# Branch C through the product of its weights, samples' v with features on partitions, and another cut of the last projection

**Profile.** The page is one execution under the profiler, slowest core; times in us unless marked ns, Lnnn a source line. Parts: engine busy times, 40 slices in busy tenths (PEclk is TensorE's granted clock), DMA queues, the critical chain, the costliest instruction groups (busy, mean ns, idle before and its releaser), DMA issues.

```text
span 2385.3 us, 43749 instructions; the slowest of 8 cores (2381.8 to 2385.5 us)
## 1 busy us (share of the span) xinstructions
PE 2315.5 (97%) x14172; PEld 1291.4 (54%) x14172; DVE 1638.3 (69%) x3303; ACT 844.0 (35%) x1576; POOL 111.8 (5%) x203
## 2 busy tenths in 40 slices
PE   2999999999999999999999999999999999999996
PEld 1444446666644445666654444566664444466664
DVE  4675676866767667776677667776676756767776
ACT  3343233433324324343233333343333432334333
POOL 0000000000000000000000000000000000000001
PEclk6999999999999999999999999999999999999998
DMA  9964465754454355565444546455444433445452
GB/s 224 177 112 73 85 124 94 105 94 81 84 101 86 71 88 95 93 104 91 79 85 85 93 81 113 74 91 99 87 85 78 76 73 74 91 83 69 90 113 81
DMA packets 54412, 225.56 MB, mean 95 GB/s; under 512 B 14960, under 2 KB 22000, under 8 KB 30896
## 3 DMA queue, kind: packets, MB, share of 16 engines
q0 software_dynamic: 26928, 192.43, 47.4%
q1 hardware_dynamic: 27264, 30.35, 4.3%
HBM read 405.14 MB, written 12.00 MB: 175 GB/s over the span
## 4 chain that ended last, share of the span: by engine, by line
PE 94%; DMA 3%; DVE 2%; issue 1%; SPq 0%; ACT 0%; DVEq 0%; ACTq 0%; POOLq 0%
PE bk L530 64%; PE bk L680 14%; PE bk L698 9%; PE bk L580 5%; DMA sb_xT<-wa 2%; PE side L544 1%; PE bk L629 1%; PE bk L643 1%; DMA sb_slot<-wm 0%; DMA sb_slot<-wa 0%; DVE sb_nwb L877 0%; DVE sb_nwb L876 0%; DVE sb_rstd L878 0%; DVE sb_xT L927 0%; DVE sb_xT L1219 0%
## 5 line engine op out<-in xcount | busy, mean ns | idle before, releaser
L530 PE MATMUL bk<-sb_hT,sb_slot 128*128 128x512 bf16 (+2 forms) x8960 | 1658.6, 338 | 1.3 <-DVE sb_tmp L882 0.7
L530 PEld LDWEIGHTS bk<-sb_hT,sb_slot 128*128 128x128 bf16 x8960 | 872.8, 98 | 687.6 <-issue 5.9
L833 ACT ACTIVATE sb_tmp<-bk 128x512 f32<-128x512 f32 (+2 forms) x480 | 247.0, 515 | 695.3 <-PE bk L530 631.9
L1168 DVE SCALAR_TENSOR_TENSOR sb_tmp<-sb_tmp,bk 128x512 f32<-128x512 f32 (+2 forms) x480 | 277.4, 583 | 298.8 <-PE bk L680 257.0
L698 PE MATMUL bk<-sb_mg,sb_slot 128*128 128x512 bf16 (+2 forms) x1280 | 226.1, 338 | 1.1 <-DVE sb_msb L890 1.1
L698 PEld LDWEIGHTS bk<-sb_mg,sb_slot 128*128 128x128 bf16 x1280 | 125.1, 98 | 99.8 <-issue 1.3
L1261 POOL DMA_DIRECT2D sb_slot<-wm x160 | 85.7, 536 | 1933.3 <-PE bk L530 1402.7
L787 ACT ACTIVATE sb_tmp<-sb_zbuf,sb_colsT 128x512 f32<-128x512 f32 (+2 forms) x80 | 58.2, 728 | 227.6 <-DVE sb_zbuf L1027 227.6
L680 PE MATMUL bk<-sb_yA,sb_slot 128*128 128x384 bf16 (+2 forms) x640 | 137.8, 338 | 0.0
L680 PE MATMUL bk<-sb_yC,sb_slot 128*128 128x384 bf16 (+2 forms) x640 | 137.8, 338 | 0.0
L680 PE MATMUL bk<-sb_yB,sb_slot 128*128 128x384 bf16 (+2 forms) x640 | 137.8, 338 | 0.0
(11 more groups left out here) (124 smaller groups left out, 1652.5 us busy)
## 6 DMA issues: line engine op xcount, KB each, us to landing
sb_slot<-wm POOLq DMA_DIRECT2D x160, 1024.0 KB, 10.1
sb_slot<-wa POOLq DMA_DIRECT2D x22, 1024.0 KB, 9.4
sb_xT<-xp SPq DMA_DIRECT2D x2, 2048.0 KB, 13.1
sb_xT<-wa SPq DMA_DIRECT2D x2, 2048.0 KB, 31.4
yp<-sb_xT SPq DMA_DIRECT2D x4, 1024.0 KB, 10.0
sb_xT<-xp SPq DMA_DIRECT2D x2, 1536.0 KB, 29.4
yp<-sb_xT SPq DMA_DIRECT2D x4, 768.0 KB, 3.5
sb_lnv<-lnv SPq DMA_DIRECT2D x8, 256.0 KB, 13.2
```

The costliest lines, as they stand in the source:

```text
L530: ins = e.matmul(bk, weights(kc), self.hT[:, kc, c0:c0 + wd], start=kc == 0, stop=kc == KC - 1)
L833: e.activation(out=gt[:, 0:n], in_=got("bank", "p_gt", *k)[:, 0:n], func=AF.Tanh, scale=0.5).then_inc(S["gt"], 1)
L1168: e.scalar_tensor_tensor(out=gt[:, 0:n], in0=gt[:, 0:n], scalar=1.0, in1=got("bank", "p_br", *k)[:, 0:n], op0=ALU.add, op1=ALU.mult).then_ ...
```

**Old kernel.**

| what | value |
|---|---|
| median time | 2390.66 us |
| profiled execution: time, span | 2387.11 us, 2385.5 us |
| TensorE busy | 2315.5 us (97%) |
| VectorE busy | 1638.3 us (69%) |
| ScalarE busy | 844.0 us (35%) |
| weight load on TensorE, mean of one (it overlaps the matmuls) | 98 ns |
| GpSimd, four final products of 128x384 | 3.85 us |
| chain that ended last, share of TensorE | 94% |

**Reference program.**

```python
h = _rmsnorm(x, norm_g) * (1 + scale) + shift
p = h @ w_in
a_b, a_c, a_h, a_g, b_u, b_v, b_g, c_x, c_g, m_a, m_b, m_c = jnp.split(p, IN_SPLITS, axis=-1)
...
v = _layernorm(jax.nn.gelu(b_v), lnv_g, lnv_b)
...
pm, pool_new = _multiscale_pool(c_x, pool_prev, start)      # trailing means over 2, 4, 8, 16 rows, less c_x
y_c = jnp.einsum('ntgi,gio->ntgo', pm.reshape(N, T, POOL_GROUPS, POOL_GROUP_DIM), pool_w)
y_c = (y_c.reshape(N, T, BRANCH_W) + pool_b) * pool_scale * jax.nn.silu(c_g)
merged = (jax.nn.sigmoid(m_a) * (y_a @ w_branch[0]) + jax.nn.sigmoid(m_b) * (y_b @ w_branch[1])
          + jax.nn.sigmoid(m_c) * (y_c @ w_branch[2]))
x = x + gate * (merged @ w_out)
```

**Change tried.** Branch C projects h by `w_cx @ pool_w`, which is made once a layer: during branch A of the first half, TensorE multiplies the transposed `w_cx` (a new weight tile, `T_CXT`) with `pool_w` in 128 matmuls of 128 columns over the four layers, and ScalarE copies the product into `cxw`. What is pooled is then the projected row itself, and the separate projection of the pooled rows goes. The last 15 rows and the samples' c_x, which are outputs, are made by 32 matmuls of 31 columns in each layer (`p_cs`), the samples' pooled states by four of 16. Group 0, with a window of two, is one subtraction of neighbouring rows; its factor of one half goes into the scale. The samples' v comes from 32 matmuls of 16 columns in each layer, features on partitions, with its sums over features by one fp32 matmul with ones, and its norm in small VectorE steps during branch A of the second half. In the last half of the last layer the output projection is cut into tiles of 512, 368 and 144 columns (160 with the samples for the norm), and the samples' part is one group of 64 matmuls of 16 columns. GpSimd multiplies the whole of the second tile in the final norm. The load of v's first weights waits for the second modulation tile instead of the fourth.

```diff
+LAST_TILES = ((0, 512, 512), (512, 368, 368), (880, 144 + NS, 144))
 def on_gpsimd(ti, kc):
-    return ti == 0 or (ti == 1 and kc < KC // 2)
+    return ti < 2
+def folds(h, m, ti):
+    return range(4 * m + 2 * ti - 8, 4 * m + 2 * ti - 6) if h == 0 and m >= 2 else ()
 ...
 # TensorE: samples' v
+                if h == 1:
+                    bk = bank("p_vs", l)
+                    for m in range(4):
+                        for kc in range(KC):
+                            c = kc * 512 + m * 128
+                            ins = e.matmul(bk[:, m * NS:(m + 1) * NS], w[:, c:c + 128], self.hT[:, kc, HALF:HW], start=kc == 0, stop=kc == KC - 1)
 ...
+                            e.matmul(bk[:, 0:8 * NS], self.onesF[:, :], self.vS[:, :, :, :].rearrange("p q a b -> p (q a b)"), start=True, stop=True).then_inc(S["p_vq"], 1)
 # TensorE: product of the weights, in branch A of the first half
+                        for i in folds(h, m, ti):
+                            wt = slot("m", l, h, T_CXT)
+                            bk = bank("p_f", l, i)
+                            for q in range(4):
+                                ins = e.matmul(bk[:, q * 128:(q + 1) * 128], wt[:, (4 * i + q) * 128:(4 * i + q + 1) * 128], self.pwb[:, i // 2, :], start=True, stop=True)
 ...
-                    for m in range(4):
-                        ins = e.transpose(bk[:, m * NS:(m + 1) * NS], self.vS[:, m * 128:(m + 1) * 128], self.ident[:, :])
+                    for g in range(4):
+                        e.matmul(bk[:, g * NS:(g + 1) * NS], self.pwb[:, g, :], self.SpB[:, g, :], start=True, stop=True)
+                    for g in range(4):
+                        o = 4 * NS + g * (15 + NS)
+                        ins = project(bk[:, o:o + 15 + NS], lambda kc: w[:, (kc * 4 + g) * 128:(kc * 4 + g + 1) * 128], HALF - 15, 15 + NS)
 # TensorE: branch C
-                            project(bk[:, 0:n], lambda kc: w[:, (kc * 4 + g) * 128:(kc * 4 + g + 1) * 128], c0, n).then_inc(S["p_cx"], 1)
+                            project(bk[:, 0:n], lambda kc: self.cxw[:, (g * 8 + kc) * 128:(g * 8 + kc + 1) * 128], c0, n).then_inc(S["p_cx"], 1)
 ...
-                            e.matmul(bk[:, 0:n], self.pwb[:, l * 4 + g - 1, :], got("pm", "pm", *k)[:, 0:n], start=True, stop=True).then_inc(S["p_yc"], 1)
 # TensorE: last projection
+                    if n > n_p:
+                        bk = bank("p_ws")
+                        for j in range(KC):
+                            for kc in range(KC):
+                                b = j % 4 * 8 + kc
+                                ins = e.matmul(bk[:, j * NS:(j + 1) * NS], w[:, b * 128:(b + 1) * 128], self.mg[:, kc, HALF:HW], start=kc == 0, stop=kc == KC - 1)
 # VectorE: group 0
+                            if g == 0:
+                                e.tensor_tensor(out=s[:, head:n_p], in0=cx[:, 15 + c0 + head:15 + c0 + n_p], in1=cx[:, 16 + c0 + head:16 + c0 + n_p], op=ALU.subtract).then_inc(S["pm"], 1)
+                                continue
 # VectorE: end
-                for kc in range(KC):
-                    if not on_gpsimd(last - 1, kc):
-                        final(1, last - 1, kc)
 # GpSimd: loads
             if k == ("m", 0, 0, T_V):
+                e.wait_ge(*self.landed("a", 0, 1))
+            if k == ("m", 0, 0, T_A):
                 e.wait_ge(S["wq_in3"], 16)
```

More of the change, by code:

```diff
@@ L27 @@
 POOL_WIN = (2, 4, 8, 16)
-RINGS = {"bank": 7, "side": 1, "tmp": 10, "pm": 8, "sq": 4, "small": 2}
+RINGS = {"bank": 7, "side": 1, "tmp": 10, "sq": 4, "small": 2}
 TILES = (((0, 512, 512), (512, 512, 512)), ((0, 384, 384), (384, 384, 384), (768, 256 + NS, 256)))
+LAST_TILES = ((0, 512, 512), (512, 368, 368), (880, 144 + NS, 144))
 O_BA = 0
@@ L54 @@
 T_WO = 18
-NT_MAIN = 20
+T_CXT = 20
+NT_MAIN = 21
 NT_ADA = 6
@@ L61, in blocks_of @@
 def blocks_of(h):
-    return [(b, 128, b * 128) for b in range(8)] + ([(8, NS, HALF)] if h == 1 else [])
+    return [(b, 128, b * 128) for b in range(8)]
 def batches_of(h):
@@ L228, in unit @@
             mark("v_n", l, h, bi)
+        if h == 1:
+            group("p_vs", (l,), ("vs_ge", l), (f,))
+            marks(("vs_ge", "vs_sq"), l)
         for m in range(4):
@@ L240, in unit @@
                 marks(("a_si", "a_ah", "a_z", "a_cv", "a_c1", "a_c0", "a_ab", "ya"), *k)
+                if (h, m, ti) == (1, 2, 0):
+                    group("p_vq", (l,), ("vs_st", l, 8), ring="side")
+                    marks(("vs_st", "v_full"), l, 8)
+                for i in folds(h, m, ti):
+                    group("p_f", (l, i), ("fold", l, i), (use("m", l, h, T_CXT),))
+                    mark("fold", l, i)
             mark("zc", l, h, m)
+            if h == 0 and m == 3:
+                mark("prep", l)
             if m == 1:
@@ L250, in unit @@
         if h == 1:
-            group("p_vt", (l,), ("mix", l), ring="side")
-            mark("mix", l)
+            group("p_cs", (l,), ("cso", l), (use("m", l, h, T_CX),), ring="side")
+            mark("cso", l)
         for g in range(5):
             if g < 4:
-                f = use("m", l, h, T_CX)
                 for ti in range(len(tiles)):
                     k = (l, h, g, ti)
-                    group("p_cx", k, ("cx",) + k, (f,))
+                    group("p_cx", k, ("cx",) + k)
                     mark("cx", *k)
[L260 to L263, removed]
+                    self.tmp("sc", k, ("yc",) + k)
+                    marks(("sc", "pm") if g else ("pm",), *k)
+                if h == 0:
+                    mark("cxo", l, g)
             if g:
@@ L334, in unit @@
             return
-        for ti in range(len(tiles)):
+        for ti in range(len(LAST_TILES)):
+            if ti == last:
+                group("p_ws", (), ("xs",), (use("m", l, h, T_WO), use("m", l, h, T_WO + 1)))
+                mark("xs")
             for j in range(KC):
@@ L735, in square @@
                 e.wait_ge(*at("xw", l - 1, h, kc, ti))
+                if (l, h) == (nl, 1) and n > n_p:
+                    e.wait_ge(*at("xs"))
             else:
@@ L787, in act @@
                         e.activation(out=acc[:, 0:n_p], in_=self.zbuf[m % 2][:, 2 + c0:2 + c0 + n_p], func=AF.Identity, bias=cb, scale=w2).then_inc(S["a_cv"], 1)
+                        for i in folds(h, m, ti):
+                            e.wait_ge(*at("p_f", l, i))
+                            e.activation(out=self.cxw[:, i * 512:(i + 1) * 512], in_=got("bank", "p_f", l, i)[:, :], func=AF.Copy).then_inc(S["fold"], 1)
                 for g in range(5):
@@ L1007, in dve, with samples_v @@
                         if h == 1 and blk >= 7:
-                            o = self.v7 if blk == 7 else self.vS
-                            e.tensor_scalar(out=o[0:rows, :], in0=g[0:rows, :], scalar1=mv[0:rows, i, 0:1], scalar2=y[0:rows, i:i + 1], op0=ALU.subtract, op1=ALU.mult)
+                            e.tensor_scalar(out=self.v7[0:rows, :], in0=g[0:rows, :], scalar1=mv[0:rows, i, 0:1], scalar2=y[0:rows, i:i + 1], op0=ALU.subtract, op1=ALU.mult)
                     e.memset(sm[0:1, 60:61], 0.0).then_inc(S["v_n"], 1)
+                def samples_v(piece):
+                    tmp = self.hs[:, :, :].rearrange("p a b -> p (a b)")
+                    mean, x, y, t = tmp[:, 0:NS], tmp[:, NS:2 * NS], tmp[:, 2 * NS:3 * NS], tmp[:, 3 * NS:4 * NS]
+                    v = self.vS[:, 0, :, :]
+                    row = lambda a: a.unsqueeze(1).broadcast_to([128, 4, NS])
+                    feature = lambda off: self.colsT[:, off + l * 4:off + l * 4 + 4].unsqueeze(2).broadcast_to([128, 4, NS])
+                    if piece == 0:
+                        e.wait_ge(*at("p_vq", l))
+                        sums = got("side", "p_vq", l)[:, 0:8 * NS].rearrange("p (q a b) -> p q b a", q=2, a=4)
+                        e.tensor_reduce(out=tmp[:, 0:2 * NS].rearrange("p (q b) -> p q b", q=2), in_=sums, axis=AX.X, op=ALU.add).then_inc(S["vs_st"], 1)
+                        e.wait_ge(*at("vs_st", l, 8))
+                        step(e.tensor_scalar(out=tmp[:, 0:2 * NS], in0=tmp[:, 0:2 * NS], scalar1=1.0 / W, scalar2=None, op0=ALU.mult), "d_samp")
+                        step(e.tensor_tensor(out=t, in0=mean, in1=mean, op=ALU.mult), "d_samp")
+                    if piece == 1:
+                        step(e.scalar_tensor_tensor(out=x, in0=x, scalar=EPS, in1=t, op0=ALU.add, op1=ALU.subtract), "d_samp")
+                        guess(x, y, t, "d_samp")
+                        step(newton(x, y, t, "d_samp"), "d_samp")
+                    if piece == 2:
+                        step(newton(x, y, t, "d_samp"), "d_samp")
+                    if piece == 3:
+                        step(e.tensor_tensor(out=v, in0=v, in1=row(mean), op=ALU.subtract), "d_samp")
+                        step(e.tensor_tensor(out=v, in0=v, in1=row(y), op=ALU.mult), "d_samp")
+                        step(e.tensor_tensor(out=v, in0=v, in1=feature(O_VG), op=ALU.mult), "d_samp")
```

(91 more changed lines are left out.)

137 lines of the change are left out of this document (67 added, 70 removed).

**Forecast.** TensorE, busy 97% of the span, was taken to bound the kernel, idle almost only at the start and end. Sum: 2390.7 - 6.5 (columns) - 5.5 (end) - 4 (start) = 2375 us, range 2366 to 2383.

**Effect.** Slower: a run takes 1.4% more time than it did.

The changed kernel takes 2423.5 us (2423.47 and 2423.52) where the kernel before took 2390.73 us: the ratio is 1.0135, with a 95% interval of 1.0118 to 1.0152. It is slower by 32.8 us.

A forecast was written before the change was run, and what follows sets the result against it.

The forecast's parts named there:

- the end: Last projection and final norm: regrouped samples, smaller last tile and GpSimd products beside VectorE's work save 5.5 us.
- the start: TensorE's 8.0 us wait for v's first weights: asking for them earlier saves half, 4 us.
- TensorE's columns: Pooling projection, v and output projection: 22 us of columns and transposes go, small matmuls come, net about 6.5 us less.
- the two ends: First microseconds and end of the kernel, where TensorE's idle time almost wholly lies: 4 us and 5.5 us less.
- The reading of 379 ns: A single 512-column matmul shows 379 ns, mostly overlapping its neighbours; about 0.43 ns a column was counted instead.
- The slow case: Small matmuls can't hide 98 ns weight loads: 400 cost up to 30 us more, time 2405 us; slower had chance 0.04.

**Why the prediction was wrong.**

The prediction was 2375 us, faster by 16 us; the kernel became slower by 32.8 us, 2423.5 us against 2390.7 us. On one core the span grew by 31.5 us, 47.5 us away from the forecast; 37.4 us of that are the first point below, 8.4 us the end and 2.4 us the start.

- **Main cause, which no term of the sum held.** The sum was TensorE's columns and the two ends, on the reading that TensorE, busy 97% of the span, waits nowhere in between. That held for the kernel before and not for the changed one. The change keeps the pooled rows of branch C in tiles of the common ring of ten until the final product. In the second halves, with three tiles to a group, the gate of a group then gets the place of its own group's pooled rows. ScalarE's gate waits for a VectorE product that waits for an earlier gate and for the pooling of the next group. Until a gate is made, its projection holds its bank of PSUM, and TensorE runs out of banks at the head of the mixing (the matmuls that mix v's rows, right behind branch C). The four mixing stages of the second halves took 166.17 us instead of 128.77 us, 37.4 us more. With the gates in four tiles of their own, and all operations the same, they took 133.10 us and the kernel 2386.14 us, level with the 2386.61 us of the kernel before in the same runs. With two tiles for the gates, so that a group waits for itself again, the kernel took 2406.01 us in a single execution. The cause is shown. Level is still not 16 us faster: what else is missing lies at the end and at the start.
- **TensorE's columns: right.** 6.5 us less were expected from the pooling's projection and v's 16-row block, which go, against the small matmuls that come. The stages of v, A and C of all halves fell by 6.4 us (818.53 to 812.16 us): the first halves gained nothing, since the product of the weights costs what the pooling's projection did, and the second halves gained 6.7 us. In the three variants that were run later the same stages fell by 7.5 to 8.6 us, so the size was right, and the agreement to 0.1 us is luck. The reading of 379 ns for a single matmul as mostly overlap was sound.
- **The slow case that was named, 2405 us if small matmuls can't hide their weight loads of 98 ns: not seen.** 128 matmuls of 31 columns took 3.8 us, 30 ns each, with a weight load of their own each. The kernel did become slower, but for the reason above, which the prediction did not name. The Trainium skill, "TensorE: Matmul & The Clock Gate", section "Wait — 56ns, not 53.3ns?", has a floor of about 25 ns from start to start of small matmuls; the trace agrees with 30 ns or less.
- **The end: wrong in sign.** 5.5 us less were expected, with GpSimd's eight products of the second tile "side by side" with VectorE's work and free; the end grew by 2.9 us. They are not free: VectorE's 368-column root operations, which are the chain there, took 1.41 us instead of 0.54 us while GpSimd multiplied. In the kernel before, GpSimd multiplied for 11.6 us at the end (7.71 and 3.85 us) and was done when these operations came, which took 0.56 us each; after the change it multiplied for 18.4 us (10.73 us for the first tile, which grew from 384 to 512 columns, and 7.62 us for the second), and the operations fell beside it. With GpSimd's products cut to 16 columns the end took 50.97 us instead of 58.08 us, which is 4.5 us below the kernel before. So the other steps at the end together gave 4.5 us of the 5.5 us that were expected, and GpSimd's products took 7.1 us; what the smaller last tile gave by itself was not measured.
- **The start: less than half of what was expected.** TensorE had waited 8.0 us for v's weights, and half of it, 4 us, was counted as gain; 1.6 us came (57.39 to 55.76 us). On this core v's weights were now there in time, but TensorE waited 6.6 us for h. h had not been much earlier in the kernel before: the ScalarE operations that end it started at 53.22 us there and at 52.94 us after the change; by estimate it was ready 0.28 us later than the 55.76 us of after, at about 56.0 us. So of the 8.0 us only about the last 1.4 us were a wait for the weights alone. On two other cores of the same die the wait was still one for the weights (6.2 and 8.3 us).

**What to carry to other kernels.**

When a change gives a tile in a shared ring a longer life, count the ring's places in order of taking: if an operation takes the place of a tile that is freed only by what depends on the operation's own group, a loop of engines forms that no sum of busy time shows. Look at the widest form of the stage (three tiles here; with two nothing was lost), and look in the trace for an engine that waits for a consumer instead of its producer. Work put on GpSimd beside a chain of VectorE is to be priced by what it does to that chain. And a wait that ends with one thing may hide another that ends shortly before it: the gain is the distance between the two, not the length of the wait.

**What the runs showed of the hardware.**

- VectorE paid for GpSimd's work, and GpSimd hardly for VectorE's. Eight GpSimd products of 512 columns took 10.73 us, 1.34 us each, and VectorE's operations on 368 columns with two inputs in SBUF took 1.41 to 1.42 us beside them instead of 0.54 us, about the length of one product; beside products of 368 columns (7.63 us, 0.95 us each) its operations on 160 columns took 0.89 to 0.90 us instead of 0.33 us. GpSimd's products took 2.6 ns a column there and 2.5 ns in the kernel before (3.85 us for four of 384), where no root operation ran beside them. An integer operation with a single SBUF input was lengthened too, 1.23 us instead of 0.35 us. Operations that read a bank of PSUM kept their length: five of 144 columns took 1.46 us beside full products and 1.61 us without them. The Trainium skill, "SBUF — State Buffer", section "Who interferes with whom", says that a VectorE operation with two SBUF inputs contends with a GpSimd operation that reads SBUF, and that the ports that they share are an exclusive lock; for the two-input operations these runs agree.
- A short stall cost clock as well. In the 8.27 us at the head of a mixing stage TensorE was busy for 2.32 us, and the mean granted clock was 0.75 there and 0.91 in the next 15.53 us, a mix of its levels of 1.2 and 2.4 GHz, before it was 1.00 again. The 96 matmuls behind the stall took 15.61 us, against 14.29 us for the same 96 in the kernel before. Over the four layers these stretches were 1.3 to 2.2 us longer than before, 6.9 us in all, on top of the waits.

```profile
449.94 14.29 PE L530 MATMUL bk<-sb_hT,sb_slot 128*128 128x384 bf16 x96
...
453.53 15.61 PE L553 MATMUL bk<-sb_hT,sb_slot 128*128 128x384 bf16 x96 [0.46 <-ACT sb_tmp L863]
```
